# Two-layer mLSTM and pooling block on eight cores: the residual x, the gate steps, the weight casts and the final norm are placed differently

## The diff under test

- **Weight casts.** Three load buffers instead of two; GpSimd casts two steps behind the load instead of one. None between the J1 tiles, four instead of three behind each A step, one a tile in J2.
- **Own chunks.** J2 is cut in J2a (keys, gates) and J2b (values); the gate steps Gc, Gt, Gb of a group stand between the parts of the next group's chunks; the weighting of the keys is a step KW of its own, ahead of its ST; keys and values are stored one chunk later; two x buffers instead of three.
- **Mixer.** K of the next chunk stands ahead of OB of this one, the weighted keys are a step `kw` behind K, and the gated product (HG) has moved from HN to a place behind S of the next chunk. In the first mixer OF, DC and OB use PSUM banks of their own. The last HT of a block goes between the `pg` and `pw` tiles.
- **x of layer 0.** The residual x (`xr`) is loaded into `hbuf`, the residual stream's own buffer, during `pg`/`pw` of the block before, and the x of the mixer's norm (`xl`) a block ahead into eight buffers, six of them in `h1T`. Before, both went through four buffers `xs`.
- **Layer 1.** The final norm of the block before stands between `w1` tiles, with a reciprocal root and three output buffers of its own, instead of between the fourth and fifth `mean` tile. The residual stream is loaded in eight parts instead of one.

The rest of the diff is renaming and bookkeeping of semaphores.

```diff
@@ -126,45 +125,69 @@
         P += [("J1", order[n], n)] + X(n + 2)
         if n % 3 == 2 and n < 27:
             P += [("wv", n // 3)]
-        elif n % 2 == 1:
-            P += cast(1)
...
     n = NOTH
-    P += [("G1s",), ("J2", 32, n)] + X(n + 2) + [("G1c",)]
+    P += [("G1s",), ("J2a", 32, n), ("J2b", 32, n)] + X(n + 2) + [("G1c",)]
     n += 1
     side = [[("G1m",)], [("G1b",)], [("G1n",)], [("Gs", 0)] + [("Gs", 1)]]
+    before = 32
     for c in groups[1]:
-        P += [("J2", c, n)] + X(n + 2) + side.pop(0)
+        P += [("J2a", c, n), ("J2b", c, n)] + X(n + 2) + [("kvst", before)] + side.pop(0)
+        before = c
         n += 1
         P += cast(1)
...
     for f in range(8):
-        P += [("A", f)] + after.get(f, []) + cast(3)
+        P += [("A", f)] + after.get(f, []) + cast(4)
     P += [("Cst",)]
-    todo = [32] + groups[1]
+    ready, weighted, stored = [32] + groups[1], [], []
+
+    def states(k):
+        out = []
+        for _ in range(k):
+            if weighted:
+                c = weighted.pop(0)
+                out += [("ST", c)]
+                stored.append(c)
+            while len(weighted) < 2 and ready:
+                weighted.append(ready.pop(0))
+                out += [("KW", weighted[-1])]
+        return out
+
+    P += states(1)
     for j in range(2, 9):
         for idx, c in enumerate(groups[j]):
-            P += [("J2", c, n)] + X(n + 2)
+            P += [("J2a", c, n)]
+            if j > 2 and idx < 2:
+                P += [("Gc", j - 1)] if idx == 0 else [("Gb", j - 1)]
+            P += [("J2b", c, n)] + X(n + 2) + [("kvst", before)]
+            before = c
             n += 1
-            for _ in range(2 if len(todo) > 4 else 1):
-                if todo:
-                    P += [("ST", todo.pop(0))]
-            P += cast(1 if idx % 2 else 2)
-        todo += groups[j]
-        if j < 8:
-            P += [("Gs", j), ("Gc", j), ("Gt", j), ("Gb", j)]
-    P += [("mixinit",), ("ring0",)]
+            if j > 2 and idx == 0:
+                P += [("Gt", j - 1)]
+            if j > 2 and idx == 1:
+                ready += groups[j - 1]
+            P += states(2 if len(ready) + len(weighted) > 3 else 1)
+            P += cast(1)
+        P += [("Gs", j)]
+    P += [("kvst", before), ("mixinit",), ("ring0",)]
+    P += [("xl", 0, c) for c in range(8)] + [("xr", 0, m) for m in range(8)]
     P += [("xm", 0, c) for c in range(8)]
-    P += [("Gs", 8), ("Gc", 8), ("Gt", 8)]
+    P += [("Gc", 8)] + states(2) + [("Gt", 8)]
+    ready += groups[8]
     qo0 = qo(0)
-    tail = [[("Gb", 8)]] + [[("ST", c)] + cast(1) for c in todo] + [[("fwd",)]] + [[("kv", 0)], [("wm", 0)]]
+    tail = [[("Gb", 8)]]
+    while ready or weighted:
+        tail += [states(1) + cast(1)]
+    tail += [[("fwd",)]] + [[("kv", 0)], [("wm", 0)]]
     P += spread(qo0, tail)
-    P += cast(4)
-    m0 = [s for s in mixer(0)]
-    P += [s for g in m0 for s in (g + cast(1))]
+    P += cast(5)
+    for g in mixer(0):
+        P += g + cast(1)
+    P += [("xl", 1, c) for c in range(8)]
...
 def mixer(i):
-    out = []
+    out = [[("K", 4 * i), ("kw", 4 * i)]]
     n = chunks_of(i)
     for ch in range(n):
         c = 4 * i + ch
-        a = [[("K", c)], [("S", c)]]
+        out.append([("S", c)])
         if ch + 1 < n:
-            a[0].append(("kv", c + 1))
-            a[1].append(("wm", c + 1))
+            out[-1] += [("kv", c + 1), ("wm", c + 1)]
         if ch > 0:
-            a.append([("HT", i, c - 1)])
-        a.append([("OF", c)])
+            out[-1] += [("HG", i, c - 1)]
+            out.append([("HT", i, c - 1)])
+        out.append([("OF", c)])
         if c < NOWN - 1:
-            a.append([("DC", c)])
-        a.append([("OB", c), ("HN", i, c)])
-        out += a
-    out.append([("HT", i, 4 * i + n - 1)])
-    return out
+            out.append([("DC", c)])
+        if ch + 1 < n:
+            out.append([("K", c + 1), ("kw", c + 1)])
+        out.append([("OB", c), ("HN", i, c)])
+    c = 4 * i + n - 1
+    return out + [[("HG", i, c)], [("HT", i, c)]]
...
 def l0(i, cast):
     P = []
-    for m in range(4):
-        P += [("xr", i, m)]
     for m in range(8):
...
             P += [("slab", "out%d" % (m // 4))]
         P += [("wout", i, m)]
-        if m + 4 < 8:
-            P += [("xr", i, m + 4)]
...
+    mixed, moved = [], {}
     if i + 1 < NBLK:
-        head = spread(head, [[("xm", i + 1, c)] for c in range(8)])
-        P += head + spread(qo(i + 1), [[("kv", 4 * i + 4)], [("wm", 4 * i + 4)]] + [cast(1) for _ in range(4)])
+        head = w1[:6] + [("nsum", "mlp", 0, i)] + w1[6:10]
+        P += spread(head, [[("xm", i + 1, c)] for c in range(8)])
+        P += spread(qo(i + 1), [[("kv", 4 * i + 4)], [("wm", 4 * i + 4)]] + [cast(1) for _ in range(4)])
         fill = mixer(i + 1)
-        fill = [g + cast(1 if k % 3 == 0 else 0) for k, g in enumerate(fill)]
+        mixed = [s for g in fill[-1:] for s in g]
+        fill = [g + cast(1 if k % 3 == 0 else 0) for k, g in enumerate(fill[:-1])]
         fill[2] = fill[2] + [("p", 0, i)]
+        P += spread(w1[10:] + w2, fill)
+        if i + 2 < NBLK:
+            moved[-1] = [("xl", i + 2, c) for c in range(8)]
+        for m in range(8):
+            moved.setdefault(min(m + 1, 7), []).append(("xr", i + 1, m))
     else:
...
 def l1(b):
-    P = [("mean", b, m) for m in range(4)]
-    if b > 0:
-        P += [("nsum", "fin", 1, b - 1)] + [("fin", b - 1, c) for c in range(8)]
-    P += [("mean", b, m) for m in range(4, 8)]
+    P = [("mean", b, m) for m in range(8)]
     for m in range(8):
         if m % 4 == 0:
             P += [("slab", "po%d" % (m // 4))]
         P += [("po", b, m)]
+        if m == 4 and b > 0:
+            P += [("nsum", "fin", 1, b - 1)]
...
-    fill = [[("p", 1, b)]]
+    fill = []
+    for c in range(8):
+        if b > 0:
+            fill += [[("fin", b - 1, c)]]
+        if 2 <= b + 2 < NBLK:
+            fill[-1:] = [fill[-1] + [("hl", b + 2, c)]] if fill else [[("hl", b + 2, c)]]
+    if b + 2 == NBLK:
+        fill += [[("hl", b + 2, 0)]]
+    fill += [[("p", 1, b)]]
     if b + 2 <= NBLK:
-        fill += [[("hl", b + 2)]] + [[("an", b + 2, c)] for c in range(8)]
-    P += spread(w1[:6] + [("nsum", "mlp", 1, b)] + w1[6:], fill, 8)
+        fill += [[("an", b + 2, c)] for c in range(8)]
+    P += spread(w1[:6] + [("nsum", "mlp", 1, b)] + w1[6:], fill, 5)
...
-        cast_f = sbs(2, 1024, F32)
+        cast_f = sbs(3, 1024, F32)
...
+        xf.append(at_off(vo_off + 2048 * 5, 1024, F32))
...
-        xs = sbs(4, TW, F32)
+        xs = sbs(2, TW, F32)
...
+        h1_off = top[0] - 32 * 1056
+        x0 = [at_off(xf_off + 2048 * i, 512, F32) for i in range(6)]
+        xst = [at_off(h1_off + 1056 * (20 + 2 * i), TW, F32) for i in range(6)]
...
-        ost = rd
+        ost = [cast_f[0][:, 0:512], cast_f[0][:, 512:1024], cast_f[1][:, 0:512]]
+        rvf = cast_f[1][:, 512:1024]
...
+        def xs_buf(i, c):
+            if i == 0:
+                return x0[c % 6]
+            return xs[c] if c < 2 else xst[c - 2]
+
+        def xf_slot(n):
+            return n % 3 if n < NOTH else n % 2
...
-                act.activation(wide(rv, T), of(key), AF.Ln, bias=EPS).then_inc(act_free.tick(key))
+                users = fin_users if kind == "fin" else rv_users
+                r = rvf if kind == "fin" else rv
+                if users:
+                    act.wait_ge(*users[-1])
+                act.activation(wide(r, T), of(key), AF.Ln, bias=EPS).then_inc(act_free.tick(key))
                 act.wait_ge(*act_free.at(key))
-                act.activation(rv[:, 0:T], rv[:, 0:T], AF.Exp, scale=-1.0 if kind == "mlp" else -0.5
+                act.activation(r[:, 0:T], r[:, 0:T], AF.Exp, scale=-1.0 if kind == "mlp" else -0.5
                                ).then_inc(act_sb.tick(("rv",) + key))
...
+            def KW(c):
+                if c == 0:
+                    return
+                dve.wait_ge(*act_sb.at(("wbb", group_of[c])))
+                dve.wait_ge(*act_free.at(("k", c)))
+                if c + 2 < NOWN:
+                    dve.wait_ge(*psum_full.at(("sd", c + 2, 1)))
+                dve.tensor_tensor(heads(kwo[c % 2]), heads(ko[c % 8]), w_all[:, c, 1, :].unsqueeze(2).to_broadcast([128, 4, 128]), ALU.mult
+                                  ).then_inc(dve_sb.tick(("kw", c)))
...
-                n = xs_use[("xr", i, m)]
                 dve.wait_ge(*psum_full.at(("wout", i, m)))
-                dve.wait_ge(*xs_in[n % 4].at(("xs", n)))
-                if i > 0:
-                    dve.wait_ge(*h_out[m].at(("h", i - 1, m)))
-                dve.tensor_tensor(wide(hbuf[:, m, :], T), of(("wout", i, m)), wide(xs[n % 4], T), ALU.add
+                dve.wait_ge(*xr_in[m].at(("xr", i, m)))
+                dve.tensor_tensor(wide(hbuf[:, m, :], T), of(("wout", i, m)), wide(hbuf[:, m, :], T), ALU.add
...
             def fin(b, c):
+                n = 8 * b + c
```

(121 more changed lines are left out.)

138 lines of the change are left out of this document (64 added, 74 removed).

## The program it belongs to

```python
def reference(x, p, ...):                      # x [4, 8192, 1024], all float32
    h = x
    for i in range(2):
        xn = rmsnorm(h, norm_mix[i])
        mix = mlstm_mixer(xn, ...) if i == 0 else pool_mixer(xn, ...)
        h = h + mix
        h = h + square(relu(rmsnorm(h, norm_mlp[i]) @ w1[i])) @ w2[i]        # 1024 -> 4096 -> 1024
        gate = sigmoid(rmsnorm(h, norm_ple[i]) @ ple_gate_w[i] + ple_gate_b[i])
        h = h + gate * (p[i] @ ple_w[i])                                     # p has 256 features
    return rmsnorm(h, norm_final)
# mlstm_mixer: q, k, v, o and gates = xn @ w_in; 4 heads, chunks of 128 tokens; a forward and a
#   backward scan over the 64 chunks, state C [256 x 128] and n [128] a head, with a running maximum m;
#   h = (h_fwd + h_bwd), normed by head, times sigmoid(o), then @ w_out
# pool_mixer: u = xn @ w_in; mean over windows of 2, 4, 8, 16 tokens minus u; grouped 256x256, scale, @ w_out
```

## The kernel as it stood

| what | value |
|---|---|
| time, median of 3 runs | 4175.62 us (4170.36 to 4221.53) |
| profiled execution: time; span of its slowest core | 4167.24 us; 4165.7 us |
| spans of the eight cores | 4132.3 to 4165.7 us |
| mean granted TensorE clock of the cores | 0.887 to 0.895 |
| PE busy (matmul) | 3345.8 us, 80% of the span |
| VectorE, ScalarE, GpSimd busy | 1679.1, 1275.9, 884.2 us |
| DMA | 708.92 MB, mean 170 GB/s |

### Its profile

One profiled execution on the slowest core, in us unless ns is written; L12 is line 12 of the kernel. 1 busy time (PEld: TensorE's weight loads), 2 busy tenths in 40 slices (PEclk: granted clock), 3 DMA queues, 4 the chain that ended last, 5 costly groups with the idle time before them and its releaser, 6 DMA issues.

```text
span 4165.7 us, 63820 instructions; the slowest of 8 cores (4132.3 to 4165.7 us)
## 1 busy us (share of the span) xinstructions
PE 3345.8 (80%) x17724; PEld 1636.4 (39%) x17724; DVE 1679.1 (40%) x3176; ACT 1275.9 (31%) x2520; POOL 884.2 (21%) x824
## 2 busy tenths in 40 slices
PE   6756565359788888979887888898989898898987
PEld 3423332224343343434343446543434343343433
DVE  3413333324444343434343443345353534445353
ACT  4313332323232323233323323233232323233232
POOL 3232111432221223122221111021111211111011
PEclk9877877579899898989899999998989899898988
DMA  8676655886676758484856355453544435353432
GB/s 234 176 192 168 174 158 164 225 192 216 167 212 177 210 155 225 168 229 157 209 179 159 132 132 175 165 184 125 177 147 151 148 122 177 123 176 123 176 127 101
DMA packets 197202, 708.92 MB, mean 170 GB/s; under 512 B 22032, under 2 KB 30608, under 8 KB 150288
## 3 DMA queue, kind: packets, MB, share of 16 engines
q1 hardware_dynamic: 195728, 702.74, 56.6%
q10 hardware_dynamic: 1152, 2.10, 0.1%
HBM read 600.22 MB, written 104.53 MB: 169 GB/s over the span
## 4 chain that ended last, share of the span: by engine, by line
PE 60%; DMA 17%; DVE 9%; issue 6%; ACT 4%; POOL 2%; SPq 1%; DVEq 0%; ACTq 0%; POOLq 0%
PE ps L599 44%; PE ps L643 8%; DMA sb<-wslab 7%; DMA sb<-xT 7%; PE ps L601 3%; DMA out<-sb 1%; DVE sb L1571 1%; DVE sb L1543 1%; ACT sb L1079 1%; DVE sb L1541 1%; DVE sb L1461 1%; DVE sb L1475 1%; DVE sb L1531 1%; PE ps L802 1%; PE ps L655 1%
## 5 line engine op out<-in xcount | busy, mean ns | idle before, releaser
L599 PE MATMUL ps<-sb 128*128 128x512 bf16 x10140 | 2356.8, 392 | 291.3 <-DVE sb L1566 114.8
L599 PEld LDWEIGHTS ps<-sb 128*128 128x128 bf16 x10140 | 1005.8, 100 | 1551.1 <-issue 500.8
L1502 DVE TENSOR_SCALAR sb<-ps 128x512 f32<-128x512 f32 (+1 forms) x512 | 350.3, 691 | 683.7 <-PE ps L599 632.0
L1105 ACT ACTIVATE sb<-sb 128x512 f32<-128x512 f32 (+2 forms) x343 | 212.3, 619 | 1091.6 <-DVE sb L1519 575.5
L643 PE MATMUL ps<-sb 128*128 128x512 bf16 (+1 forms) x2608 | 521.0, 357 | 4.2 <-DVE sb L1517 2.0
L1142 ACT ACTIVATE sb<-sb 128x512 bf16<-128x512 f32 (+1 forms) x512 | 320.0, 629 | 559.6 <-DVE sb L1502 558.8
L1694 POOL TENSOR_TENSOR sb<-sb 128x512 f32<-128x512 f32 (+2 forms) x196 | 246.9, 1260 | 605.6 <-ACT sb L1105 602.2
L643 PEld LDWEIGHTS ps<-sb 128*128 128x128 bf16 x2608 | 228.1, 102 | 272.2 <-issue 60.7
L1639 POOL CAST sb<-sb 128x1024 bf16<-128x1024 f32 x152 | 158.4, 1042 | 580.3 <-DMA sb<-wslab 580.1
L1517 DVE TENSOR_TENSOR sb<-ps,sb 128x512 f32<-128x512 f32 (+1 forms) x128 | 88.5, 691 | 469.8 <-PE ps L599 385.0
L1691 POOL TENSOR_TENSOR sb<-sb 128x512 f32<-128x512 f32 (+2 forms) x49 | 63.2, 1290 | 975.5 <-ACT sb L1105 975.5
(11 more groups left out here) (183 smaller groups left out, 2547.4 us busy)
## 6 DMA issues: line engine op xcount, KB each, us to landing
sb<-wscr SPq DMA_DIRECT2D x364, 1024.0 KB, 5.5
sb<-wslab SPq DMA_DIRECT2D x180, 512.0 KB, 6.9
wscr<-sb SPq DMA_DIRECT2D x180, 256.0 KB, 5.9
sb<-x SPq DMA_DIRECT2D x64, 512.0 KB, 4.9
sb<-xT SPq DMA_DIRECT2D x112, 256.0 KB, 9.8
sb<-hscr SPq DMA_DIRECT2D x8, 2048.0 KB, 13.8
out<-sb SPq DMA_DIRECT2D x64, 256.0 KB, 2.0
hscr<-sb SPq DMA_DIRECT2D x56, 256.0 KB, 2.6
```

The lines of the kernel that those rows point to most:

```text
L599: return pe.matmul(PS[0:M, b, 0:T], lhsT=lhsT, rhs=rhs[:, 0:T], start=start, stop=stop)
L1105: act.activation(sqt[c % 2][:, 0:T], src, AF.Square).then_inc(act_sb.tick(("sq",) + key + (c,)))
L1502: dve.tensor_scalar(wide(rt[n % 2], T), of(key), 0.0, None, ALU.max).then_inc(dve_free.tick(key))
```

## A guess before measuring

The prediction took TensorE, busy 80% of the span, to bound the kernel; 295 us of waits and 25 us of clock make 320 us, so 4175.6 - 320 = 3855 us, with 3740 to 3990 us as the range.

## On the chip

Change in run time: -5.4%.

The changed kernel takes 3973.91 us (median of 5 runs) against 4175.62 us before; the ratio is 0.946, with a 95% interval of 0.937 to 0.955. Both kernels have some runs in which the cores of a die are granted a lower clock throughout; the ratios here leave those out, the medians don't.

What follows compares the result with a forecast made beforehand.

Steps and rivals of the forecast that it cites:

- Final norm moved between `w1` tiles: Layer 1: TensorE's 114.8 us wait for the mean's copy, behind the final norm on VectorE, shrinks by 100 us.
- Transposes waiting for the cast of x: Their 162.6 us wait, behind weight casts on GpSimd, shrinks by 60 us: the part in the first 150 us goes.
- weighted keys made earlier: State update: its 57.1 us wait for the weighted keys shrinks by 45 us, since KW makes them earlier.
- Two details: Casts leaving J1 tiles free the wait in the first 150 us; eight more casts come in the backlogged A steps.
- Transposed keys hidden by an earlier transpose K: Scores: their 84.4 us wait for the transposed keys shrinks by 70 us, hidden by K ahead of OB.
- x loads and the rest: The gate steps, the product HG and the early x loads give 20 us together.
- 25 us from the clock: Granted clock is 1.00 where TensorE never stops, 0.87 where it does; fewer stops give back some 25 us.
- The case against, slab fetches late behind other loads: Seven blocks: buffer loads waiting for stores delay slab fetches in the in-order queue; about 4260 us; slower had chance 0.03.

## Review

### Why the prediction was right in its direction and too high in its gain

The main cause of the measured 5.4% is this: at two places TensorE's next operand no longer stands in a queue behind other work. In layer 1 the copy of the mean on VectorE no longer stands behind the final norm: the stage went from 1463 to 1354 us, and with only the norm put back it took 1427 us, so 72 us hang on it. In the own chunks the cast of x on GpSimd stands behind fewer weight casts: the stage went from 459 to 376 us, and it took 464 us with only those casts put back; they were taken out of the first mixer, which got 18 us shorter, so 70 us net hang on them. Together that is 142 of the 208 us between the two profiles; the other 36 us of layer 1 and the 22 us ahead of the own chunks were not taken apart. Layer 0, 44% of the time, gave nothing (1822 to 1843 us), because one number in the change, which neither its description nor the prediction mentions, blocks the DMA queue in seven of the eight blocks. With the cut between the `w1` and the q tiles put back from ten tiles to eight, layer 0 takes 1672 us and the kernel 3817.7 us.

- **Forecast 3855 us, 320 us of gain; measured 3973.9 us, 202 us of gain.** The time lies in the range of 3740 to 3990 us, near its end. The forecast had 295 us of waits and 25 us of clock. On core 5, as an example, TensorE is busy 50 us less in all and idle 161 us less, so the clock gave twice what was counted and the waits little more than half.
- **Final norm moved between `w1` tiles, 100 us.** The place was right, and layer 1 gained 109 us. But the move itself is 72 of them; that the sum came out is luck, since the other 36 us belong to parts that were not priced (the third output buffer, the reciprocal root of its own, the loads in parts).
- **Transposes waiting for the cast of x, 60 us; weighted keys made earlier, 45 us.** The sum, 105 us, came out: all up to the first mixer gained 22 + 83 us. That is luck in part, since the split did not. The wait for the cast of x fell by 86 us (162.6 to 76.5) and the one for the weighted keys from 57 to about 23 us, but with the casts alone put back nothing was left of the gain in the own chunks. I added up waits of one stage as though each were paid for by itself; there GpSimd's line of casts ends last, and a shorter wait elsewhere only lengthens the wait for it. Two details were as forecast. In the first 150 us, where no cast stands between the tiles any more, the wait for the cast of x fell from 52.0 to 27.2 us, and the A matmuls, the sums over the other half's chunks, start 31 us earlier. And four casts instead of three behind each of them have a price: from their end to the first own chunk it took 52 instead of 45 us (medians over the cores).
- **Transposed keys hidden by an earlier transpose K, 70 us; x loads and the rest, 20 us.** This is the step that failed: layer 0 gained -21 us where up to 90 us were counted (the 20 hold the gate steps of the own chunks too). The wait for the transposed keys did vanish, 84.4 us in all and 70.3 of it in layer 0. In its place TensorE waits 95.8 us in layer 0 for the load of k, none before. I asked whether the copy would be ready for an earlier K, not whether K's own operand would have been issued, and read past `w1[6:8]` becoming `w1[6:10]`. That cut keeps a ring buffer in use across the q and o tiles; the slab fetch that wants it stops the queue for 27 to 31 us in each of seven blocks, with k, v, the state and the casts behind it. Moved alone into the kernel before, the cut costs 75 us in layer 0 (4255.4 us in all, ratio 1.017). Taken alone out of the changed kernel, it gives 171 us in the profiles, 138 to 171 us when the other versions that keep it are compared. With the cut back at eight, the order of the mixer is worth 60 us, near the 70 forecast, and the rest of the change 90 us. The 60 us are net: the new order makes TensorE wait 77.1 us for the gated product, 7.0 us in the old order, a wait that the prediction did not count.
- **25 us from the clock.** The sign was right, the size half of what came. Core 5 lost 12 us of busy time ahead of the own chunks (clock 0.87 to 0.90), 19 in them (0.74 to 0.81), 6 in the first mixer and 21 in layer 1 (0.93 to 0.97); layer 0, at 0.92 both times, took 7 us more. With the cut back, layer 0 of that core loses 111 us of idle time and 50 us of busy time, at a clock of 0.95.
- **The case against, slab fetches late behind other loads,** named the right queue and the wrong stop. It blamed the loads of the residual that wait for stores of the block before. With these loads put two tiles later, the queue's wait for the stores fell from 154 to 67 us between 900 and 2400 us, and layer 0 stayed within its scatter (1814 us against 1810 to 1843).

### What to carry to other kernels

When a plan is cut somewhere else, count the ring: a slab that is in use on both sides of an interlude holds its buffer through it, and the first fetch that wants this buffer stops everything behind it in an in-order DMA queue. Cut at slab ends. And before an operation is moved ahead to hide a wait, look at when its own operand is issued; and before several waits of one stage are added up, name the one that ends last.

### What the runs showed of the hardware

- Idle time of TensorE costs more than itself. In layer 0 of the changed kernel with its cut put back, 111 us less of idle time came with 50 us less of busy time for the same matmuls (core 5, clock 0.92 to 0.95). In layer 1 the stretch in which TensorE waits for the final norm had a clock of 0.87 before; with the norm elsewhere it was 0.95. With only the norm put back, the clock of layer 1 as a whole was 0.95 instead of 0.97. The sums over all of core 5, before and after, hold 50 us less of busy time:

```profile
sum 4152.00, PE 3353.72 PEld 1639.05 DVE 1668.49 ACT 1275.63 POOL 882.87; mean PE 670.74 PEld 327.81 DVE 333.70 ACT 255.13 POOL 176.57
```

```profile
sum 3941.00, PE 3303.89 PEld 1622.99 DVE 1707.56 ACT 1278.62 POOL 883.10; mean PE 660.78 PEld 324.60 DVE 341.51 ACT 255.72 POOL 176.62
```

- With a third load buffer for the casts, and the cast two steps behind its load, GpSimd's wait moved from the loads to the stores. Of the page's groups, the cast of the kernel before, then of the one after:

```profile
L1639 POOL CAST sb<-sb 128x1024 bf16<-128x1024 f32 x152 | 158.4, 1042 | 580.3 <-DMA sb<-wslab 580.1
```

```profile
L1714 POOL CAST sb<-sb 128x1024 bf16<-128x1024 f32 x152 | 160.7, 1057 | 764.3 <-DMA wscr<-sb 759.2
```

  It waited 580 us for loads and now 759 us for stores out of the two buffers that hold the results. The third buffer was not tried alone.
- The residual's stores into DRAM, 256 KB each, took 2.6 us to land before and 7.0 us after, where each is followed by a load into the buffer that it has left. The eight stores of the last block, which no such load follows, still take 2.6 us. With the loads two tiles later it is 6.8 us, so how close the load stands is not what slows the stores; the cause stays open.
